# A streaming encoder step with experts: gathers of 96 token rows in place of 128, and an index fill left out

## The chip, the cores and the metric

The kernel runs on one core of a Trainium2 chip. The metric is the device time of one execution in microseconds (us): the median of three runs. TensorE (PE) multiplies matrices, VectorE (DVE) and ScalarE (ACT) work elementwise, GpSimd (POOL) builds constants and issues the indirect DMAs, SyncE (SP) issues the weight loads. All DMAs, whoever issues them, are carried out by the core's 16 DMA engines.

## The reference, cut to what matters

One layer of a hybrid encoder is run over 256 prompt frames and 32 sample frames, 288 tokens of 2048 channels in float32. The first part is a combined projection, stick-breaking attention, a gated recurrence and an output projection, added to the input: this gives `x1`. The second part is the one that the change touches, a hierarchical mixture of experts over `x1`, and after it a final norm:

```python
g_logits = (hf @ wg) + bg                       # 4 groups, one is chosen for each token
sub_sel = sub[chosen group]                     # 4 experts in it, the two best are taken
out = sum over e of combine[:, e] * ((silu(gate_e) * up_e) @ wd[e])
y = rmsnorm(x1 + out, final_norm_g)
```

There are 16 experts in 4 groups. The weights of one expert are 2048 x 1024 and 512 x 2048 floats, 12 MB, and all 192 MB are read once.

## The kernel before, in words

The code is written out engine by engine; each engine's program order is the order of the lines, and semaphores join them. Nothing reorders it.

**The first part** (until about 1147 us) streams 1 MB weight tiles through a ring and writes `x1` for each block of 128 channels. POOL stores `x1` from SBUF to three tensors in DRAM, `x1_low` (channels 0 to 1023), `x1_high` (1024 to 1919) and `x1_tail` (the last 128).

**Routing.** When the last of 16 logit products is done (semaphore `logit_ps`), DVE copies the logits out (L1914, `lgT`), PE transposes and adds them, DVE chooses groups and experts, PE counts ranks, and DVE makes for each group a list of token numbers in `idx`. A group holds at most CAP = 96 tokens in the ordinary path; `idx` has 128 partitions. Partitions 96 to 127 of the column used by the gathers hold zeros, written once by the memset at L1913, so they point at token 0.

**The gathers.** For each of the 4 groups POOL issues indirect DMAs (`rows_in`, L720, L723, L727) that fetch the group's token rows of `x1` from DRAM into `xs`, one token to a partition: 1024 channels from `x1_low`, 896 from `x1_high`, 128 from `x1_tail`. For the first group the tail comes from PE and is not gathered; the store of `x1_tail` (L742) stands right behind its two gathers. PE then spreads `xs[0:96]` to the experts' slots (L1461) and adds it as the residual (L1486); partitions 96 to 127 of `xs` are read by nothing. When the residual is taken, `xs` is free and the next group's gathers go out. Results are written back with indirect DMAs of 96 rows (`rows_out`, L734).

**The weight stream.** SP loads the experts' weights as 192 pieces of 1 MB (`raw`, L580; each 128 partitions of 8 KB) in a fixed order (`STREAM`) into 21 places. The first 17 pieces go out during the end of the first part and the routing. Piece 17 and those after it wait for the routing and for the first gather, since their places lie over `x1` and beside it:

```python
elif n == 17:
    sp.wait_ge(lg_ps, 1)
    sp.wait_ge(x1_out, 16 * len(X1_PARTS) + 16)
    sp.wait_ge(token_ps, 2)
    sp.wait_ge(xs_low_in, 16)
    sp.wait_ge(xs_in, 16)
elif n >= LEAD:
    sp.wait_ge(eh_done, 2 * BEFORE[n] + 2)
```

From piece 21 on each waits until PE has used up what lay in its place. PE consumes the pieces in the same order (`column_pair`, L1435). Once in the stream SP also loads the final norm's gain (L612), one row of 2048 floats copied to 96 partitions, 768 KB. At the very start SP loads the input `x0` in blocks of 96 tokens: two loads of 96 partitions by 8 KB (L482), then one of 64 (L483) and one of 32 partitions (L484).

Of the kernel before, what the change touches and what calls it, by code (L numbers as in the profile page):

```python
# [22 lines left out]
P = 128  # L23
# [21 lines left out]
CAP = 96  # L45
# [63 lines left out]
LAST = (KT - 1) * P  # L109
HALF = D // 2  # L110
# [51 lines left out]
def build(nc, x_prompt, x_sample, x_channels, cache_kT, cache_v, state_conv, state_lru, norm1_g, w_in, conv_w,  # L162
# [9 lines left out]
    def sb(name, shape, dt=F32):  # L172
        size = 2 if dt == BF16 else 4
        for s in shape[1:]:
            size *= s
        here[0] = (here[0] + 31) // 32 * 32
        t = nc.alloc_sbuf_tensor_at(name, shape, dt, offset=here[0])
        here[0] += size
        return t
# [129 lines left out]
    idx = sb("idx", [P, NG, 3], I32)  # L309
# [28 lines left out]
    xs = sb("xs", [P, D])  # L338
# [37 lines left out]
    x1_low = nc.dram_tensor("x1_low", (T, HALF), F32, kind="Internal").ap()  # L376
    x1_high = nc.dram_tensor("x1_high", (T, LAST - HALF), F32, kind="Internal").ap()
    x1_tail = nc.dram_tensor("x1_tail", (T, P), F32, kind="Internal").ap()
# [8 lines left out]
    with ExitStack() as ctx:  # L387
# [249 lines left out]
        def _(pool):  # L637
# [79 lines left out]

            def rows_in(column, tail=True):

                pool.indirect_dma_start(xs[:, 0:HALF], None, x1_low,  # L720
                                        bass.IndirectOffsetOnAxis(ap=idx[:, column, 2:3], axis=0),
                                        bounds_check=T - 1, oob_is_err=False).then_inc(xs_low_in, 16)
                pool.indirect_dma_start(xs[:, HALF:LAST], None, x1_high,  # L723
                                        bass.IndirectOffsetOnAxis(ap=idx[:, column, 2:3], axis=0),
                                        bounds_check=T - 1, oob_is_err=False).then_inc(xs_in, 16)
                if tail:
                    pool.indirect_dma_start(xs[:, LAST:], None, x1_tail,  # L727
                                            bass.IndirectOffsetOnAxis(ap=idx[:, column, 2:3], axis=0),
                                            bounds_check=T - 1, oob_is_err=False).then_inc(xs_in, 16)

            def rows_out(column):
# [6 lines left out]
            pool.wait_ge(x1_out, 16 * len(X1_PARTS))  # L738
            pool.wait_ge(token_ready, 1)
            rows_in(0, False)  # L740
            pool.wait_ge(x1_ready, KT)
            pool.dma_start(x1_tail_v, x1[:, :, LAST:]).then_inc(x1_out, 16)  # L742
            pool.wait_ge(x1_out, 16 * len(X1_PARTS) + 16)
            for g in range(NG):
                if g + 1 < NG:
                    pool.wait_ge(token_ready, g + 2)
                    pool.wait_ge(xs_free, 4 * (g + 1))
                    rows_in(g + 1)
                pool.wait_ge(idx_ready, g + 1)
                pool.wait_ge(yo_ready, 4 * (g + 1))  # L750
                rows_out(g)
            pool.wait_ge(routed, 1)
            n = pool.value_load(cnt_i[0:1, 0:1], min_val=0, max_val=T + ES)
            with pool.If(n > CAP):
                pool.wait_ge(y_out, 32 * NG)
                for nth in range(NG, NG * (1 + len(WINDOWS))):
                    pool.wait_ge(token_ready, nth + 1)
                    rows_in(0)
                    pool.wait_ge(idx_ready, nth + 1)
                    pool.wait_ge(yo_ready, 4 * (nth + 1))  # L760
                    rows_out(0)
                pool.wait_ge(y_out, 32 * NG * (1 + len(WINDOWS)))
# [893 lines left out]
        def _(v):  # L1656
            own = Steps(v, dve_s)
# [252 lines left out]
                                ALU.subtract).then_inc(x1TL_ready, 1)  # L1910

            v.wait_ge(logit_ps, KT)
            own.step(v.memset(idx[CAP:P, :, 2:3], 0))  # L1913
            v.tensor_copy(lgT[:, :], bank[4][0:40, 0:T]).then_inc(lgT_ready, 1)  # L1914
            v.wait_ge(sums_ready, FT * KT)
            v.tensor_reduce(ssq[:, :].rearrange("p (f a) -> p f a", a=1), ssqp[:, :, :], AX.X, ALU.add)\
# [284 lines left out]
```

## Time and profile before

| what | value |
|---|---|
| median of 3 runs | 1638.14 us (1638.13 to 1638.17) |
| the profiled execution's own time | 1639.32 us |
| its span in the trace | 1637.5 us |
| PE busy | 1580.5 us (97%) |
| DVE, ACT, POOL busy | 707.6, 627.8, 141.3 us |
| moved by DMA | 400.04 MB, mean 244 GB/s |
| of it by POOL's queue (software_dynamic) | 2544 packets, 8.85 MB, 1.4% of the engines' time |

The profiled execution took 1.18 us more than the median and 1.82 us more than its span. Times in views are counted from the span's start. PE's busy time is an average over stages with different limits: the share of the 16 DMA engines and the GB/s by stretch of time say more in the last third, where the weights of the experts stream in.

### The profile page before, as it was taken

Reading aid. Unit: us, or ns where it says so; the run is one execution under the profiler, and the core shown is the slowest. Engines: PE = TensorE matmul, PEld = TensorE weight load, DVE = VectorE, ACT = ScalarE, POOL = GpSimd, SP = SyncE. Lnnn points to the kernel's source line nnn. Section 1 sums busy time; section 2 is a strip of 40 time slices with the busy share of each in tenths; the row PEclk is TensorE's granted clock in tenths of the full one; section 3 lists DMA queues with packets and bytes.
Section 4 is the critical chain, followed back from the end, with each engine's and each line's share of the span. In section 5 each row is a group of like instructions: output and inputs, shape, how many; then the busy total and the mean of one; then the engine's idle time right before and its main releaser. Section 6 shows DMA issues by size and latency. Waiting matters only on the chain.

```text
span 1637.5 us, 27781 instructions
## 1 busy us (share of the span) xinstructions
PE 1580.5 (97%) x10825; PEld 1277.9 (78%) x10825; DVE 707.6 (43%) x1120; ACT 627.8 (38%) x1062; POOL 141.3 (9%) x193
## 2 busy tenths in 40 slices
PE   7999999999999999999999999999999999899896
PEld 7999999999999999999999999999533333333221
DVE  5888897434444544444444444654311110210111
ACT  6666666333344444444443333543211211301212
POOL 2544451000000000000000000000000000000000
PEclk9999999999999999999999999999999999999999
DMA  7344344443554455445444447685899999999995
GB/s 221 136 161 155 151 160 176 183 155 154 186 205 154 150 190 189 156 150 183 109 196 156 178 179 212 255 308 201 346 396 416 421 421 421 421 420 422 420 421 238
DMA packets 95545, 400.04 MB, mean 244 GB/s; under 512 B 26368, under 2 KB 45680, under 8 KB 50384
## 3 DMA queue, kind: packets, MB, share of 16 engines
q1 hardware_dynamic: 85312, 385.41, 62.1%
q0 software_dynamic: 2544, 8.85, 1.4%
q10 hardware_dynamic: 7616, 4.79, 0.9%
q8 instruction: 48, 0.79, 0.2%
q14 instruction: 25, 0.20, 0.0%
HBM read 389.51 MB, written 13.43 MB: 246 GB/s over the span
## 4 chain that ended last, share of the span: by engine, by line
PE 78%; DMA 10%; ACT 4%; issue 3%; DVE 3%; POOL 1%; SPq 0%; ACTq 0%; DVEq 0%; POOLq 0%
PE bank L1222 16%; PE bank L1224 16%; PE bank L1223 16%; PE bank L1435 14%; DMA raw<-in_expert_w_up 5%; DMA raw<-in_expert_w_down 4%; PE bank L1461 2%; PE bank L1397 2%; PE bank L1395 2%; PE bank L1396 2%; ACT wH L773 1%; PE bank L1326 1%; PE bank L1486 1%; ACT L839 1%; PE bank L1502 1%
## 5 line engine op out<-in xcount | busy, mean ns | idle before, releaser
L1222 PE MATMUL bank<-hH,wH 128*128 128x288 f32 x1792 | 538.4, 300 | 5.8 <-ACTq L841 2.6
L1224 PE MATMUL bank<-hH,wL 128*128 128x288 f32 x1792 | 531.3, 296 | 0.0
L1664 DVE TENSOR_TENSOR wL<-ring,wH 128x1024 fp32r<-128x1024 f32 x320 | 388.1, 1230 | 330.8 <-ACT wH L773 322.9
L1223 PE MATMUL bank<-hL,wH 128*128 128x288 f32 x1792 | 523.4, 292 | 0.0
L773 ACT ACTIVATE wH<-ring 128x1024 fp32r<-128x1024 f32 x319 | 334.5, 1057 | 478.1 <-PE bank L1224 436.1
L1222 PEld LDWEIGHTS bank<-hH,wH 128*128 128x128 f32 x1792 | 337.3, 188 | 12.4 <-issue 6.5
L1223 PEld LDWEIGHTS bank<-hL,wH 128*128 128x128 f32 x1792 | 341.7, 191 | 0.5 <-issue 0.2
L1224 PEld LDWEIGHTS bank<-hH,wL 128*128 128x128 f32 x1792 | 336.4, 188 | 0.0
L1435 PE MATMUL bank<-raw,hgs 128*64 128x512 f32 x1024 | 244.8, 602 | 20.6 <-DMA raw<-in_expert_w_up 14.8
L1435 PEld LDWEIGHTS bank<-raw,hgs 128*64 128x64 f32 x1024 | 65.4, 136 | 158.0 <-issue 103.1
L1222 PE MATMUL bank<-oH,wH 128*128 128x288 f32 x512 | 151.8, 296 | 0.4 <-DVE oL L1763 0.4
L1224 PE MATMUL bank<-oH,wL 128*128 128x288 f32 x512 | 151.8, 297 | 0.0
L1223 PE MATMUL bank<-oL,wH 128*128 128x288 f32 x512 | 149.3, 292 | 0.0
L1435 PE MATMUL bank<-raw,actT 128*64 128x512 f32 x512 | 124.1, 600 | 7.0 <-DMA raw<-in_expert_w_down 6.6
L2036 DVE SCALAR_TENSOR_TENSOR silu<-bank,es,silu 64x512 f32<-64x512 f32 x16 | 12.1, 756 | 205.0 <-ACT silu L1065 200.8
L1223 PEld LDWEIGHTS bank<-oL,wH 128*128 128x128 f32 x512 | 97.6, 191 | 0.0
L1222 PEld LDWEIGHTS bank<-oH,wH 128*128 128x128 f32 x512 | 96.2, 188 | 1.0 <-DVE oL L1763 0.7
L1224 PEld LDWEIGHTS bank<-oH,wL 128*128 128x128 f32 x512 | 95.9, 187 | 0.0
L1435 PEld LDWEIGHTS bank<-raw,actT 128*64 128x64 f32 x512 | 33.4, 136 | 78.2 <-issue 60.8
L1065 ACT ACTIVATE silu<-bank,es 64x512 f32<-64x512 f32 x16 | 10.9, 681 | 185.3 <-PE bank L1435 185.2
L1397 PE MATMUL bank<-hH,wL 128*128 128x288 f32 x256 | 75.8, 296 | 0.0
L1395 PE MATMUL bank<-hH,wH 128*128 128x288 f32 x256 | 75.7, 296 | 0.0
(312 smaller groups left out, 1457.0 us busy)
## 6 DMA issues: line engine op xcount, KB each, us to landing
raw<-in_expert_w_up SPq DMA_DIRECT2D x128, 1024.0 KB, 26.7
ring<-in_w_in SPq DMA_DIRECT2D x111, 1024.0 KB, 5.2
raw<-in_expert_w_down SPq DMA_DIRECT2D x64, 1024.0 KB, 27.0
ring<-in_w_pb SPq DMA_DIRECT2D x16, 1024.0 KB, 6.8
ring<-in_w_pa SPq DMA_DIRECT2D x16, 1024.0 KB, 6.9
ring<-in_w_o SPq DMA_DIRECT2D x16, 1024.0 KB, 5.2
kcT<-in_cache_k SPq DMA_DIRECT2D x16, 256.0 KB, 2.7
cV<-in_cache_v SPq DMA_DIRECT2D x16, 256.0 KB, 3.0
```

The costliest lines, as they stand in the source:

```text
L773: a.activation(wH[2 * (slot % 2) + half][:, :, :], ring[slot][:, 8 * half:8 * half + 8, :], ACT.Copy).then_inc(hi_ready, 1)
L839: a.activation(gy[:, :], acc[1][:, 0:T], ACT.Gelu_apprx_tanh).then_inc(gy_ready, 1)
L1222: pe.matmul(dst, hi, rH[:, k, :], start=(k == 0), stop=False)
L1223: pe.matmul(dst, hi, rL[:, k, :], start=False, stop=False)
L1224: ins = pe.matmul(dst, lo, rH[:, k, :], start=False, stop=(k == KT - 1))
L1326: pe.matmul(ov[:, TP:T], cV[:, b, kb, :], pS[:, kb * TS:(kb + 1) * TS], start=(kb == 0), stop=False, skip_group_check=True)
L1395: pe.matmul(dst, hi, hH[:, k, :], start=(k == 0), stop=False, skip_group_check=True)
L1396: pe.matmul(dst, hi, hL[:, k, :], start=False, stop=False, skip_group_check=True)
L1397: ins = pe.matmul(dst, lo, hH[:, k, :], start=False, stop=(k == KT - 1), skip_group_check=True)
L1435: ins = pe.matmul(dst[c * ES:(c + 1) * ES, :], w, raw[slot][:, 1024 * half + 512 * c:1024 * half + 512 * (c + 1)], start=first, stop=last)
L1461: return pe.matmul(dst.rearrange("p (e s) -> p e s", e=count), xs[0:CAP, c:c + 2 * P - 1:2], R[:, first:first + count, 0, :].bitcast(F32), ...
L1664: v.tensor_tensor(lo[:, :, :], ring[slot][:, 8 * half:8 * half + 8, :], hi[:, :, :].bitcast(F32), ALU.subtract).then_inc(lo_ready, 1)
```

## The change

The three gathers of a group are issued for the first 96 partitions of `xs` with the first 96 indices, in place of 128. The memset that filled the other 32 indices is gone. All else is as before; so later lines move up by one.

```diff
-                pool.indirect_dma_start(xs[:, 0:HALF], None, x1_low,
-                                        bass.IndirectOffsetOnAxis(ap=idx[:, column, 2:3], axis=0),
+                pool.indirect_dma_start(xs[0:CAP, 0:HALF], None, x1_low,
+                                        bass.IndirectOffsetOnAxis(ap=idx[0:CAP, column, 2:3], axis=0),
                                         bounds_check=T - 1, oob_is_err=False).then_inc(xs_low_in, 16)
-                pool.indirect_dma_start(xs[:, HALF:LAST], None, x1_high,
-                                        bass.IndirectOffsetOnAxis(ap=idx[:, column, 2:3], axis=0),
+                pool.indirect_dma_start(xs[0:CAP, HALF:LAST], None, x1_high,
+                                        bass.IndirectOffsetOnAxis(ap=idx[0:CAP, column, 2:3], axis=0),
                                         bounds_check=T - 1, oob_is_err=False).then_inc(xs_in, 16)
                 if tail:
-                    pool.indirect_dma_start(xs[:, LAST:], None, x1_tail,
-                                            bass.IndirectOffsetOnAxis(ap=idx[:, column, 2:3], axis=0),
+                    pool.indirect_dma_start(xs[0:CAP, LAST:], None, x1_tail,
+                                            bass.IndirectOffsetOnAxis(ap=idx[0:CAP, column, 2:3], axis=0),
                                             bounds_check=T - 1, oob_is_err=False).then_inc(xs_in, 16)
...
             v.wait_ge(logit_ps, KT)
-            own.step(v.memset(idx[CAP:P, :, 2:3], 0))
             v.tensor_copy(lgT[:, :], bank[4][0:40, 0:T]).then_inc(lgT_ready, 1)
```

On POOL, from the last stores of `x1` over the first group's gathers to the second group's (- is before, + is the changed kernel; the second number of a gather is the floats of a row):

```order
 L716 DMA x_high<-x_all 96x3x384
-L720 DMA xs<-x_low,idx 128x1024
-L723 DMA xs<-x_high,idx 128x896
+L720 DMA xs<-x_low,idx 96x1024
+L723 DMA xs<-x_high,idx 96x896
 L742 DMA x_tail<-x_all 96x3x128
-L720 DMA xs<-x_low,idx 128x1024
-L723 DMA xs<-x_high,idx 128x896
-L727 DMA xs<-x_tail,idx 128x128
+L720 DMA xs<-x_low,idx 96x1024
+L723 DMA xs<-x_high,idx 96x896
+L727 DMA xs<-x_tail,idx 96x128
```

No DMA changes its place; each gather has 96 rows, and the third and fourth group's read the same.

On DVE, from the last block of the output projection into the routing, before:

```order
L1909 TENSOR_TENSOR x1TL<-yT,x1TH 128x288
L1913 MEMSET idx 32x4
L1914 COPY lgT<-bank 40x288
L1916 TENSOR_REDUCE ssq<-ssqp 96x3
L1919 RECIPROCAL rstd<-rms 96x3
```

and in the changed kernel:

```order
L1909 TENSOR_TENSOR x1TL<-yT,x1TH 128x288
L1913 COPY lgT<-bank 40x288
L1915 TENSOR_REDUCE ssq<-ssqp 96x3
L1918 RECIPROCAL rstd<-rms 96x3
```

The copy of the logits is now the first instruction behind the wait for them. SP, PE and ACT have the same rows as before.

## Rows read from the trace of the kernel before

**Rows 1.** Busy time by stretch: span, us and (count) by engine, PEclk, DMA share, GB/s
```profile
1147.00:1163.30 16.30, 14.83 (x116) 13.17 (x116) 10.49 (x56) 5.73 (x18) 2.90 (x3) 1.00 0.79 287
1163.30:1165.50 2.20, 2.20 (x13) 0.86 (x10) 0.00 (x0) 0.65 (x3) 0.00 (x0) 1.00 0.53 112
1165.50:1616.80 451.30, 423.68 (x2014) 150.50 (x2010) 59.03 (x116) 72.71 (x162) 14.76 (x15) 1.00 1.01 418
```
**Rows 2.** Chain of waits in the weight stream: start, us, what
```profile
1380.02 10.15 PE bank L1435 x47
1390.17 26.36 DMA raw<-in_expert_w_up
...
1586.55 30.26 DMA raw<-in_expert_w_down
...
1616.85 1.94 PE bank L1435 x8
```
**Rows 3.** Chain of waits from the last logits to the first gather's landing
```profile
1147.88 0.06 DVE idx L1913
1147.94 0.03 issue
1147.97 0.46 DVE lgT L1914
...
1156.23 4.29 DMA xs<-x_low,idx
...
1160.56 2.15 PE bank L1461 x16
```
**Rows 4.** Waits of SP's queue, 1147 to 1170: us, times, longest
```profile
SPq L605 <- DMA xs<-x_low,idx: 13.4, 1, 13.4
SPq L606 <- DMA x_tail<-x_all: 2.7, 1, 2.7
```
**Rows 5.** POOL in order of time: start, us, instruction, idle before it
```profile
1156.23 1.12 POOL L720 DMA_INDIRECT xs<-x_low,idx  x1 [9.81 <-DVE idx L1977]
...
1235.13 1.00 POOL L727 DMA_INDIRECT xs<-x_tail,idx  x1 [0.30 <-issue]
1299.81 0.97 POOL L734 DMA_INDIRECT out<-yo,idx  x1 [63.68 <-ACT yo L1058]
1301.08 0.93 POOL L734 DMA_INDIRECT out<-yo,idx  x1 [0.30 <-issue]
```
**Rows 6.** DMAs of 1156 to 1163: packets of all queues, then POOL's queue alone
```profile
DMA packets 332, 1.37 MB, mean 195 GB/s; under 512 B 64, under 2 KB 80, under 8 KB 304
...
q0 software_dynamic: 288, 1.13, 54.5%
```
**Rows 7.** Stretches with the later gathers, and with the first write-back
```profile
1234.00:1246.00 12.00, 12.00 (x62) 3.92 (x58) 2.14 (x3) 2.26 (x4) 1.82 (x2) 1.00 1.01 416
1343.00:1355.00 12.00, 12.00 (x62) 3.84 (x58) 2.14 (x3) 2.26 (x4) 1.55 (x2) 1.00 1.01 416
1457.00:1469.00 12.00, 10.13 (x50) 3.16 (x46) 2.14 (x3) 2.26 (x4) 1.80 (x2) 1.00 1.01 416
1301.00:1312.00 11.00, 11.00 (x60) 5.09 (x56) 1.38 (x2) 1.14 (x4) 0.93 (x1) 1.00 1.01 419
```
**Rows 8.** Stretches before and in the load of the gain, and without either
```profile
1215.00:1222.00 7.00, 7.00 (x37) 2.50 (x34) 1.17 (x7) 0.00 (x0) 0.00 (x0) 1.00 1.02 422
1222.00:1230.00 8.00, 8.00 (x30) 1.98 (x29) 0.00 (x0) 0.00 (x0) 0.00 (x0) 1.00 1.01 277
...
1260.00:1280.00 20.00, 20.00 (x104) 7.56 (x104) 2.32 (x4) 2.75 (x5) 0.00 (x0) 1.00 1.01 421
```
**Rows 9.** SP in order of time: start, us, the issue of the gain
```profile
1213.42 0.43 SPq L612 DMA_DIRECT2D gain<-in_final_norm_g  x1
```
**Rows 10.** DMA issues: KB each, median us from issue to landing
```profile
gain<-in_final_norm_g SPq DMA_DIRECT2D x1, 768.0 KB, 15.8
...
xs<-x_tail,idx POOLq DMA_INDIRECT x3, 9.4
```
**Rows 11.** Stretches at the start: the loads of the input, then of weights
```profile
3.00:8.00 5.00, 2.37 (x23) 2.37 (x24) 0.00 (x0) 1.36 (x2) 2.33 (x13) 1.00 1.03 256
8.00:12.00 4.00, 4.00 (x63) 4.00 (x61) 1.44 (x2) 2.63 (x4) 0.00 (x0) 1.00 1.03 208
17.00:18.00 1.00, 1.00 (x17) 1.00 (x18) 0.71 (x1) 1.00 (x2) 0.00 (x0) 1.00 1.00 410
```
**Rows 12.** The stretch in which the weight stream runs out
```profile
1614.00:1622.00 8.00, 7.34 (x36) 2.27 (x36) 1.29 (x2) 3.36 (x6) 0.00 (x0) 1.00 0.56 227
```
**Rows 13.** PE in order of time: the second group's first spread, after its gathers
```profile
1246.48 1.21 PE L1461 MATMUL bank<-R,xs 96*128 96x128 f32 x8
```

## The prediction, made before the changed kernel had run

> **What bounds the kernel now.** I read the stretches of busy time first. From 1165.5 to 1616.8 us the DMA engines are busy at a share of 1.01 and move 418 GB/s, with PE busy beside them for 423.68 of 451.30 us [rows 1]. Two resources look full, so the chain of waits has to say which one sets the pace. Up to 1390 us it runs through PE, which lives on the 17 pieces loaded ahead; from 1390.17 on it is a row of waits for `raw`, 26 to 30 us each from issue to landing, the last of them ending at 1616.85 [rows 2]. So the weight stream, which never pauses, sets the end: whatever the DMA engines lose or save at any time after 1165.5 shows in full at the end, also where PE does not wait at that moment. Behind 1616.85 stands work of PE, ACT, DVE and POOL that the change does not touch.
>
> The stream's start hangs on a gate. SP's first issue behind it is held by the landing of the first gather, 13.4 us of waiting, and by 2.7 us more for what lands behind it [rows 4]; until then the engines run short of work, 287 GB/s and then 112 [rows 1]. The gather itself hangs on the routing chain, in which the memset is one link [rows 3].
>
> So there are two places where the change can act: the gate at 1163.3 (once), and three gathers inside the saturated stream.
>
> **The memset.** It starts at 1147.88 and the copy behind it at 1147.97 [rows 3]: 0.06 of work and 0.03 of issue leave the chain, and nothing else was late there (both wait for the same logits). -0.09 us.
>
> **Issuing on POOL.** A gather of 128 rows holds POOL for 1.00 to 1.12 us, a write-back of 96 rows for 0.93 to 0.97 [rows 5]. The store of `x1_tail` stands behind two gathers. Between nothing and -0.2 us; I take -0.1, the middle, since the write-backs are not gathers.
>
> **The first gather's landing.** POOL's queue moves 1.13 MB here (two gathers of 0.524 and 0.459 MB and the store), and the whole core makes 195 GB/s [rows 6]: it is not full. A quarter of the gathers' bytes, 0.246 MB, at that rate would be 1.3 us. The other end: if a 96-row transfer slows by 277/422 as below, the remaining 0.737 MB take 0.737/(195 x 0.66) = 5.7 us in place of 0.983/195 = 5.0, +0.7. The landing itself is 4.29 us after the start, of which 1.12 is issue [rows 3, 5]. I take -0.1: most of that time depends on neither.
>
> **Three gathers in the stream.** Each moves 128 rows of 8 KB, 1.049 MB. The stretches of 12 us that hold them run at 416 GB/s beside 421 without [rows 7, 8]: 5 x 12 = 60 KB lost, 0.14 us. So a gather of 128 rows costs 1.049/421 = 2.49 plus 0.14, 2.6 us of the stream; it is paid by its bytes.
>
> The trace has no gather of 96 rows, but it has loads into 96 partitions, and they are not paid by their bytes. The gain, 768 KB into 96 partitions, is issued at 1213.42 and lands 15.8 us later [rows 9, 10]. From 1222 to 1230 the engines are as busy as ever (1.01) and move 277 GB/s where it was 422 just before [rows 8]: 145 x 8 = 1.16 MB lost, 2.75 us, beside 0.786/421 = 1.87 us for its own bytes. Price 4.6 us. Its source is one row read 96 times, so the rate might be the source's fault. Against that stand the first loads of the kernel: two of 96 partitions with rows all different, then one of 64 and one of 32 partitions. The engines are full (1.03) and move 256 GB/s, then 208, and once weights of 128 partitions flow, 410 [rows 11]. The write-back, which reads 96 partitions of SBUF, loses nothing (419) [rows 7]. So it is writing into fewer than 128 partitions that is dear.
>
> The bounds for a gather of 96 rows (0.786 MB): by bytes alone 1.87 us, -0.62 with the gathers' price by bytes; by the first loads' rate 0.786/256 = 3.07, +0.4 against 2.6; by the gain 4.6, +2.0. I take the gain: same size, same partitions, same stream beside it. 3 x 2.0 = +6.0 us (from -1.9 over +1.3).
>
> The Trainium skill (SBUF — State Buffer, section "Door 1: The DMA port swizzle") says that the partition number selects one of 16 write ports, that 0 to 63 lie on eight of them and 64 to 127 on the other eight. By it 96 rows keep eight ports as loaded as 128 rows do, so that a port-bound stream would gain nothing; the trace's 208 GB/s for 64 and 32 partitions agrees with half the ports, and 277 is lower than that rule alone gives.
>
> **The slowest DMA engine.** A piece is ready when its last engine is done. From 1614 to 1622 the stream runs out at a mean of 227 GB/s [rows 12]: (421 - 227) x 8 = 1.55 MB, 3.7 us by which the last engines trail an even split. If the one 96-partition load in the stream made all of that, three more would add 11 us; if none, 0. I take a quarter, 0.9 per gather (four transfers other than weights in the stream, one of them of this kind): +2.8.
>
> **What is hidden.** A gather that lands later could hold PE at its first spread. The second group's last gather starts at 1235.13, lands 9.4 us later (the median), and the spread begins at 1246.48 [rows 5, 10, 13]: 2 us of slack. Beyond it PE would wait, but its pieces are loaded well ahead there and the stream goes on; I cost it at 0. Were that cover gone, it is the lateness less 2 us.
>
> **Sum.** -0.09 - 0.1 - 0.1 + 6.0 + 2.8 = +8.5 us. The profiled execution, 1639.32 us (1637.5 of span and 1.82 around it), becomes 1647.8; it lies 1.18 us over the median shown, so the median should be 1638.14 + 8.5 = 1646.6 us. Likeliest own range: from +3 (between the first loads' price and the gain's) to +15 (6 + 9), 1641 to 1653.
>
> **Rivals.**
> *The rows are paid by their bytes* (faster). The place is the same three gathers: POOL's queue might split 96 indices so that nothing collides, and the gain's loss be that of its single source row. For it: 128-row gathers are paid by bytes [rows 7]. Against: the first loads [rows 11], and the store of 96 partitions in POOL's queue: 80 packets are under 2 KB and 64 under 512 B [rows 6], so 16 short ones lie between: one to each engine, as 18 pieces of 512 B each leave if eight go into a packet. So POOL's queue seems to deal 96 partitions out six to an engine. Price: -1.9 - 0.3 = -2.2, 1635.9 us; with the first gather's full 1.3 it reaches -3.4. It decides if the stretches with gathers stay at 416 GB/s or more.
>
> *No change in the stream*: eight of the 16 engines keep eight rows each and the others have four, so the fullest engine saves nothing and little is lost. For it: 256 GB/s at the start is less than full but more than half. Against: 277 GB/s beside the gain. Price: the gate alone, -0.3, 1637.9 us. The Trainium skill's rule cited above (SBUF — State Buffer, "Door 1") would bring out this time too; the trace bears it out only for 64 and 32 partitions.
>
> *Worse than the gain*: a gather shares each engine with a weight packet in turn, so its collisions last longer than those of the gain, which all engines reach at about the same time, and the slow engines are the same each time. Price: the bounds' sum, 6 + 11 = +17, 1655 us. Against: 128-row gathers land within 10 us and would have to be several times longer.
>
> **Chances.** Forecast 0.66, by bytes 0.17, no change 0.12, worse 0.05. 0.2% of this kernel is 3.3 us, about what a measurement can tell from no change: slower than 1641.4 is the forecast less its lowest part (0.60) and the worse one, 0.65; faster than 1634.9 only the first rival with the full gate, 0.05; the rest, 0.30, lies within. The range of 8 in 10 leaves out the first rival (0.13 of it) and the top: 1637 to 1653 us.
>
> **What would show it.** In the changed trace: the stretches of 12 us behind each later gather at about 350 to 390 GB/s with a share of 1.0 (the forecast), or at 416 and over (first rival); POOL's queue with about 1 MB less in either case (4 x 32 rows of 8 KB); the last stretch running out over more than 8 us if the slow engines add up; the memset's 0.09 us gone between the logits and `lgT`; the gate within half a us of 1163.3. I am wrong if the gathers keep the stream's rate, and wrong in size if the engines that trail are not those that the gain delays.

## The result and the profile after

The changed kernel takes 1641.74 us (median of 20 runs, 1640.82 to 1643.63) beside 1638.51 for the kernel before on the same chips (20 runs, 1637.62 to 1640.52): a ratio of 1.0021, 95% interval 1.0014 to 1.0027. It is 3.2 us slower. The sign and the place, the weight stream, were forecast; the size was not, 8.5 us had been predicted.

The stretches of busy time of the changed kernel, the three behind the later gathers and the first write-back. They answer to [rows 7]; the columns are as there, DMA share and GB/s last. The fourth group's gathers go out 2 us later than before, at 1457.44, and their stretch goes with them:

```profile
1234.00:1246.00 12.00, 12.00 (x62) 3.98 (x60) 2.14 (x3) 2.26 (x4) 1.90 (x2) 1.00 1.02 354
1343.00:1355.00 12.00, 12.00 (x62) 3.93 (x58) 2.14 (x3) 2.26 (x4) 1.65 (x2) 1.00 1.02 352
1458.00:1470.00 12.00, 9.18 (x48) 2.87 (x42) 2.14 (x3) 2.26 (x4) 2.37 (x3) 1.00 1.02 350
1301.00:1312.00 11.00, 11.00 (x60) 5.10 (x57) 1.38 (x2) 1.14 (x4) 0.94 (x1) 1.00 1.01 419
```

Where 416 GB/s had flowed there are now about 352, though the engines are as busy (1.02) and have fewer bytes to move. The write-back of 96 rows is unchanged at 419. The stretch of the gain is unchanged too (it answers to [rows 8]), and so is a stretch without either:

```profile
1222.00:1230.00 8.00, 8.00 (x30) 2.17 (x30) 0.00 (x0) 0.00 (x0) 0.00 (x0) 1.00 1.01 278
1260.00:1280.00 20.00, 20.00 (x104) 7.43 (x102) 2.32 (x4) 2.75 (x5) 0.00 (x0) 1.00 1.01 421
```

POOL's queue moves 1.03 MB less, on the page of the changed kernel (queue, kind: packets, MB, share of 16 engines), and yet its share of the engines' time stays at 1.4%:

```profile
q0 software_dynamic: 2352, 7.82, 1.4%
```

Around one gather the same shows, and also who loses. In the DMA view of 1230 to 1250, 20 us, the weights' queue (q1) and POOL's (q0) had before

```profile
q1 hardware_dynamic: 1004, 7.31, 88.3%
q0 software_dynamic: 256, 1.05, 13.1%
```

and in the changed kernel

```profile
q1 hardware_dynamic: 940, 6.84, 88.9%
q0 software_dynamic: 208, 0.79, 12.6%
```

Three quarters of the gather's bytes take nearly its whole time, and a weight packet takes longer beside them: 0.889 x 16 x 20 us / 940 = 0.30 us on average, where it was 0.28.

The gate opened a little earlier. SP's queue in order of time shows the first issue behind it, which in the kernel before came at 1163.34:

```profile
1163.03 0.82 SPq L580 DMA_DIRECT2D raw<-in_expert_w_up  x2
```

The last landing that PE waits for, in the chain of waits (start, us, what), lets PE go on at 1620.07 where [rows 2] had 1616.85; behind it the chain is as it was:

```profile
1589.90 30.12 DMA raw<-in_expert_w_down
1620.03 0.04 issue
1620.07 1.94 PE bank L1435 x8
```

So the whole difference, 3.2 us (spans 1640.7 and 1637.5), arises in the weight stream between 1163 and 1620. The time from the first issue behind the gate to the end of that last landing is used below as the length of the stream: 453.5 us before (1163.34 to 1616.81), 457.0 in the changed kernel (1163.03 to 1620.02). That is one execution of each kernel; the runs below with 96 rows in the first gather alone and with skipped rows have 453.3 and 453.7.

The sum from these rows: a gather of 96 rows costs its own 0.786/421 = 1.87 us and (421 - 352) x 12 = 0.83 MB lost beside it, 1.97 us, together 3.84; a gather of 128 rows costs 2.63 [rows 7]. That is +1.2 each, +3.6 for three; the gate gives 0.3 back.

### The profile page after: what moved, and what is told of

Read it like the earlier page. It is cut to its first block, busy times and chain, and to the rows that moved or that the text cites. A ratio compares the mean times of both kernels' runs of the same rounds, so it can differ in the third digit from the quotient of the medians.

```text
span 1640.7 us, 27780 instructions
## 1 busy us (share of the span) xinstructions
PE 1580.6 (96%) x10825; PEld 1277.5 (78%) x10825; DVE 707.7 (43%) x1119; ACT 627.7 (38%) x1062; POOL 141.2 (9%) x193
## 4 chain that ended last, share of the span: by engine, by line
PE 72%; DMA 13%; ACT 5%; issue 5%; DVE 4%; POOL 1%; ACTq 0%; SPq 0%; DVEq 0%; POOLq 0%
PE bank L1222 15%; PE bank L1224 15%; PE bank L1223 15%; PE bank L1435 12%; DMA raw<-in_expert_w_up 7%; DMA raw<-in_expert_w_down 5%; PE bank L1397 2%; PE bank L1461 2%; PE bank L1395 2%; PE bank L1396 2%; ACT wH L773 1%; ACT L839 1%; PE bank L1326 1%; DVE rc L1739 1%; DVE hs L1751 1%
## 5 line engine op out<-in xcount | busy, mean ns | idle before, releaser
L1664 DVE TENSOR_TENSOR wL<-ring,wH 128x1024 fp32r<-128x1024 f32 x320 | 388.0, 1230 | 329.8 <-ACT wH L773 321.5
```

Source lines behind the costliest of these rows:

```text
L1664: v.tensor_tensor(lo[:, :, :], ring[slot][:, 8 * half:8 * half + 8, :], hi[:, :, :].bitcast(F32), ALU.subtract).then_inc(lo_ready, 1)
```

## The experiments

All are built from the kernel before. Each time is beside runs of the kernel before on the same chip, and the interval is of the ratio.

**Which gathers cost: the first, at the gate, or the later ones, in the stream.** In one run only the first group's gathers have 96 rows:

```diff
 def rows_in(column, tail=True):
+    n = P if tail else CAP       # the first group is the one without a tail
-    pool.indirect_dma_start(xs[:, 0:HALF], ... ap=idx[:, column, 2:3] ...
+    pool.indirect_dma_start(xs[0:n, 0:HALF], ... ap=idx[0:n, column, 2:3] ...
```

> The first group's gathers of 96 rows, the three later ones of 128, with the fill of the unused indices kept. Theory A (the cost sits in the saturated weight stream): the stretches behind the later gathers go back to 416 GB/s and the time to that of before, within 0.5 us, since the first gather runs while the DMA engines have nothing else. Theory B (the cost sits at the gate, where the first gather holds the weight stream back): about 3 us slower than before.

Measured: 1637.46 us beside 1638.37, ratio 0.9997 (0.9988 to 1.0006): no difference that shows. Its stretches are those of before:

```profile
1234.00:1246.00 12.00, 12.00 (x63) 4.37 (x60) 2.14 (x3) 2.19 (x4) 0.83 (x1) 1.00 1.01 416
1343.00:1355.00 12.00, 12.00 (x62) 4.37 (x58) 2.14 (x3) 1.96 (x4) 0.50 (x1) 1.00 1.01 416
1457.00:1469.00 12.00, 9.79 (x50) 2.95 (x46) 2.14 (x3) 1.59 (x4) 0.13 (x1) 1.00 1.02 417
```

The other run has it the other way round (`n = CAP if tail else P`):

> The first group's gathers of 128 rows, the three later ones of 96, fill kept. Theory A: all of the change's +3.2 us (3 gathers at about 1.2 us), with the three stretches of 12 us at 350 to 355 GB/s. Theory B: the time of before, within 0.5 us, or a little less by 3 x 0.62 us of bytes.

Measured: 1643.09 us beside 1638.37, ratio 1.0030 (1.0018 to 1.0043), all of the change's loss or a little more; the interval holds its 3.2 us. Its stretches:

```profile
1234.00:1246.00 12.00, 12.00 (x63) 4.31 (x59) 2.14 (x3) 2.26 (x4) 0.76 (x1) 1.00 1.02 345
1343.00:1355.00 12.00, 12.00 (x64) 4.40 (x60) 2.14 (x3) 2.01 (x4) 0.45 (x1) 1.00 1.02 354
1457.00:1469.00 12.00, 10.26 (x51) 3.43 (x52) 2.14 (x3) 2.26 (x4) 2.94 (x3) 1.00 1.02 352
```

Theory B, the gate, falls: the cost sits in the saturated stream alone.

**Fewer rows or another layout.** Both kernels of the result differ in two things at once, the bytes moved and the partitions over which a DMA is spread. This run moves the bytes of the changed kernel in the layout of the kernel before:

```diff
-own.step(v.memset(idx[CAP:P, :, 2:3], 0))
+own.step(v.memset(idx[CAP:P, :, 2:3], int(FAR)))   # 4096: over the bound, the row is skipped
```

> Gathers of 128 indices as before, but the 32 unused ones are filled with a number out of bounds in place of 0, so that the DMA skips these rows: 96 rows are moved, as in the changed kernel, in the layout of 128. Theory A (what costs is that 96 partitions are dealt out six to an engine, not the number of rows): no loss, the stretches at 416 GB/s or a little above, the time that of before or down to 1.9 us less (0.25 of the gathers' bytes), nearer to 0 if the engines of the lower partitions still carry all their rows. Theory C (fewer rows cost as such, for instance by shorter packets): +3 us as in the changed kernel.

Measured: 1638.55 us beside 1638.37, ratio 1.0000 (0.9991 to 1.0009). In the DMA view of 1232 to 1246 POOL's queue has the changed kernel's bytes in the 256 packets of before (the changed kernel has 208), and the stretches keep the rate of before:

```profile
q0 software_dynamic: 256, 0.79, 14.2%
```

```profile
1234.00:1246.00 12.00, 12.00 (x63) 4.39 (x60) 2.14 (x3) 2.18 (x4) 0.74 (x1) 1.00 1.02 415
1343.00:1355.00 12.00, 12.00 (x63) 4.37 (x58) 2.14 (x3) 1.97 (x4) 0.51 (x1) 1.00 1.02 416
1457.00:1469.00 12.00, 9.74 (x50) 3.16 (x48) 2.14 (x3) 2.26 (x4) 1.00 (x1) 1.00 1.02 416
```

So it is the layout: 96 rows spread as 128 lose no more than 128 rows do, 96 rows spread as 96 lose 0.83 MB of the stream. What in the layout does it is not shown: no view names the engine that carried a packet.

Nor does the quarter of bytes left out save anything that shows, though by its bytes it would be 3 x 0.62 us: the interval excludes 1.9 us, and the stream is as long as before, 453.7 us beside 453.5. The time saved turns up at the end, where, by the mean share, engines run out earlier while the last landing does not come sooner. The 8 us around the last landing (1615.91 here, 1616.81 in [rows 12]) move

```profile
1613.00:1621.00 8.00, 7.41 (x36) 2.24 (x36) 1.29 (x2) 3.26 (x6) 0.00 (x0) 1.00 0.38 154
```

where it was a share of 0.56 and 227 GB/s. The Trainium skill (SBUF — State Buffer, section "Door 1: The DMA port swizzle") says that partitions 0 to 63 lie on eight of the 16 SBUF ports and 64 to 127 on the other eight. By it the rows left out unload only the second eight, and a stream that waits for the fullest would gain nothing; the measured 1.0000 and the uneven end agree with it.

**Does the same hold for a plain load?** The prediction had priced the gathers by the gain. Here the gain is loaded to all 128 partitions, a third more bytes:

```diff
-gain = sb("gain", [CAP, D])        ... partition_broadcast(CAP)
+gain = sb("gain", [P, D])          ... partition_broadcast(P)
```

> The kernel before, with the gain loaded to 128 partitions in place of 96 (1 MB in place of 768 KB, the same single source row). Theory A: the load is paid by its bytes, 2.5 us in place of 4.6, so about 2.1 us faster than before, and 1222 to 1230 us goes from 277 to about 420 GB/s. Theory D (the gain is slow since one row is read again and again): 277 GB/s or less stays for a third longer, 0 to 1.5 us slower.

Measured: 1636.66 us beside 1638.37, ratio 0.9991 (0.9982 to 1.0000), 1.7 us faster; the interval just reaches no difference, but the stream is 451.3 us long in place of 453.5. The stretch that ran at 277 GB/s [rows 8] is gone, and so is theory D, the single source row. The second row is the stream running out, which answers to [rows 12]:

```profile
1222.00:1230.00 8.00, 8.00 (x30) 1.96 (x26) 0.00 (x0) 0.00 (x0) 0.00 (x0) 1.00 1.01 420
...
1610.50:1618.50 8.00, 7.37 (x36) 2.27 (x36) 1.29 (x2) 3.30 (x6) 0.00 (x0) 1.00 0.58 237
```

**Both of these.**

> The kernel before with both changes of the two runs before: the gain loaded to 128 partitions, and 128-index gathers whose 32 unused indices are out of bounds. If the gain's load is the only one of the two that the stream pays for by its layout: 1.7 to 2.1 us faster than before, as with the gain alone. If the skipped rows free engine time once no other load leaves the engines at odds: up to 1.9 us more, 4 us faster.

Measured: 1636.47 us beside 1638.23, ratio 0.9988 (0.9979 to 0.9997): the gain's 1.8 us. The interval is too wide to say that there is nothing more, but the length of the stream says it, 451.3 us in this run and in the one before. The skipped rows save nothing here either.

**How the loss goes with the number of rows.** The three later gathers have 64 rows in one run and 112 in another; the first group's keep 128 in both:

```diff
-pool.indirect_dma_start(xs[:, 0:HALF], ... ap=idx[:, column, 2:3] ...
+n = 64 if tail else P           # in the other run 112
+pool.indirect_dma_start(xs[0:n, 0:HALF], ... ap=idx[0:n, column, 2:3] ...
```

> Gathers of 64 rows in all groups (rows 64 to 95 of a group are left out, so tokens there get stale rows: its time alone counts). Layout theory (writing into part of the partitions makes transfers collide, the more the fewer): 64 rows cost no less than 128, the stretches stay well under 416 GB/s, the time 0 to 3 us over that of before. Byte theory: 3 x 1.25 us less than before, 4 us faster.

It says all groups; in the run the three later ones had 64 rows, which are those in the stream. Measured: 1640.38 us beside 1638.23, ratio 1.0015 (1.0006 to 1.0025). Its stretches (the gathers move half the bytes of before):

```profile
1234.00:1246.00 12.00, 12.00 (x60) 3.95 (x58) 2.14 (x3) 2.26 (x4) 1.73 (x2) 1.00 1.02 343
1343.00:1355.00 12.00, 12.00 (x62) 3.92 (x58) 2.14 (x3) 2.26 (x4) 1.53 (x2) 1.00 1.02 359
1457.00:1469.00 12.00, 9.97 (x44) 3.04 (x44) 2.14 (x3) 2.26 (x4) 2.89 (x3) 0.93 1.02 358
```

> The three later gathers with 112 rows (seven to each of 16 engines), the first with 128, fill kept. Layout theory (any split of rows that is not that of 128 partitions collides with the weights' packets): stretches of 12 us at about 350 GB/s, 4 us and more in price each, the time 3 to 4 us over that of before. If only the missing fourth of the partitions counts, half of the loss at 96 rows: stretches at about 385 GB/s, 1 to 2 us over before.

Measured: 1643.91 us beside 1638.85, ratio 1.0037 (1.0024 to 1.0050), the slowest of all. Its stretches, each from about 1 us behind the first issue of its gathers:

```profile
1232.00:1244.00 12.00, 12.00 (x62) 4.06 (x60) 2.14 (x3) 2.26 (x4) 2.23 (x3) 1.00 1.02 343
1341.00:1353.00 12.00, 12.00 (x60) 3.92 (x58) 2.14 (x3) 2.26 (x4) 2.00 (x2) 1.00 1.02 350
1460.00:1472.00 12.00, 8.85 (x46) 2.82 (x42) 2.14 (x3) 2.26 (x4) 2.13 (x3) 1.00 1.01 343
```

The loss beside a gather is nearly the same for all three: (421 - 353) x 12 = 0.82 MB for 64 rows, 0.83 for 96, (421 - 345.3) x 12 = 0.91 for 112. One stretch differs from the next by more than these do (0.74 to 0.94 MB). So the price is about 2 us for not having 128 rows, and the bytes on top of it: 0.524/421 + 1.9 = 3.2 us, 3.8 and 0.918/421 + 2.16 = 4.3. Less the 2.63 of 128 rows and times three that is +1.7, +3.6 and +5.1 us; measured were +2.2, +3.2 (+4.7 in the run that left the first gather at 128 rows, as these two do) and +5.1. The streams are 1.9, 3.5 (4.2) and 5.6 us longer than before. "In between" is the wrong way to think of 112 rows: they cost no less than 96. That they cost more is what the lengths of the streams say, 459.1 beside 457.7 us; the intervals of the two times overlap.

**Why the gain was dearer than a gather.** The gain lost 1.16 MB [rows 8], a gather of 96 rows, with the same bytes, 0.83. Two things differ besides: the gain has one source row, and it goes through SP's queue behind weights, while a gather's packets come from POOL's queue beside them. First 96 different source rows; the gain's values are then not the reference's, so that the time alone counts:

```diff
-sp.dma_start(gain[:, :], final_norm_g ... .partition_broadcast(CAP))
+sp.dma_start(gain[:, :], x_prompt[0, 0:CAP, :])
```

> The kernel before with the gain's 96 partitions loaded from 96 different rows of the input (so the gain's values are not the reference's). If the single source row has no part in the gain's price: 1222 to 1230 us at 277 to 310 GB/s and the time of before. If it has: nearer to the 350 GB/s of the 96-row gathers, and 0.8 us faster.

Measured: 1638.02 us beside 1638.23, ratio 0.9996 (0.9986 to 1.0005):

```profile
1222.00:1230.00 8.00, 8.00 (x30) 2.00 (x29) 0.00 (x0) 0.00 (x0) 0.00 (x0) 1.00 1.01 290
```

(421 - 290) x 8 = 1.05 MB: most of the gain's loss stays without the single source row. Over the 20 us from 1212 the loss is 1.04 MB (369 GB/s), and 1.10 to 1.24 (366 to 359 GB/s) in the seven kernels here in which SP loads the one row to 96 partitions: the source row is worth 0.2 MB at most. Then the gain as it was, but issued from POOL (SP's three lines for it are gone):

```diff
 pool.wait_ge(x1_out, 16 * len(X1_PARTS) + 16)
+pool.wait_ge(eh_done, 2 * SLOT.index(GAIN_SLOT) + 2)
+pool.dma_start(gain[:, :], final_norm_g ... .partition_broadcast(CAP)).then_inc(gain_in, 16)
```

> The kernel before with the gain's load (96 partitions, one source row) issued from POOL's queue, as the gathers are, so that each engine takes its packets in turn with weight packets; it is issued when its place is free, earlier than SP did. If the queue makes the difference between the gain's price (4.6 us by its stretch) and a 96-row gather's (3.8): its stretch loses about 0.8 to 0.9 MB against 421 GB/s in place of 1.16, and the time is 0.8 us less. If the size of rows or the source does: 1.16 MB lost as before and the time of before.

Measured: 1638.19 us beside 1638.23, ratio 0.9998 (0.9989 to 1.0007). POOL issues it at 1194.58, and its stretch is

```profile
1198.00:1206.00 8.00, 8.00 (x46) 4.22 (x47) 0.69 (x1) 2.17 (x8) 0.00 (x0) 1.00 1.01 314
```

(421 - 314) x 8 = 0.86 MB, as much as beside a gather. By the rows the queue sets the two prices apart; the load also goes out 19 us earlier in this run, which was not tried by itself. The 0.8 us that this should save lies within the interval of the time, which therefore says nothing for or against; the stream is 452.8 us long, 0.6 shorter than before. Why a load in SP's own queue loses more was not tried.

**A version that beats both.** The first loads of the input are also of 96 partitions [rows 11]. Widened to 128, beside the wider gain:

```diff
-x0 = sb("x0", [TB, FT, D])
+x0_all = sb("x0", [P, FT, D]); x0 = x0_all[0:TB, :, :]
 for f in range(2):
-    sp.dma_start(x0[:, f, :], xp[:, f, :])
+    sp.dma_start(x0_all[:, f, :], x_prompt[0, TB * f:TB * f + P, :])
```

> The kernel before with the gain loaded to 128 partitions and also the first two loads of the input (96 tokens each) widened to 128 partitions, the other 32 partitions taking the tokens that follow and being read by nothing. Layout theory: beside the 1.8 us of the gain, the two input loads take 2.1 MB at about 400 GB/s, 5.2 us, in place of 1.57 MB at 256, 6.1 us, so up to 1 us more, 2.8 us faster than before. If the start is slow for another reason: 256 GB/s stays, the bytes cost 2 us more, and the gain's 1.8 us is all but lost.

Measured: 1634.53 us beside 1638.85, ratio 0.9974 (0.9964 to 0.9983), 4.3 us faster, more than the 2.8 that were expected (the interval begins at 2.8). The first stretch of [rows 11] and the gain's:

```profile
3.00:8.00 5.00, 2.36 (x23) 2.37 (x24) 0.00 (x0) 2.34 (x4) 2.33 (x13) 1.00 1.03 421
1222.00:1230.00 8.00, 8.00 (x29) 2.02 (x30) 0.00 (x0) 0.00 (x0) 0.40 (x1) 1.00 1.01 419
```

In place of 256 GB/s the input now comes at 421, with a third more bytes, and in the list of DMA issues it lands sooner (KB each, median us to landing; before 768 KB and 7.5 us):

```profile
x<-in_x_prompt SPq DMA_DIRECT2D x2, 1024.0 KB, 6.2
```

The stream is 2.0 us shorter than before, as with the gain alone. At the start ACT takes up the third block of the input 1.6 us sooner, where at most 1 had been expected; ACT in order of time has here

```profile
12.25 1.91 ACT L783 ACTIVATE xn<-x 96x2048 f32<-96x2048 f32 x1 [1.18 <-DMA x<-in_x_sample]
```

and in the kernel before

```profile
13.86 1.91 ACT L782 ACTIVATE xn<-x 96x2048 f32<-96x2048 f32 x1 [1.10 <-DMA x<-in_x_sample]
```

The other 0.7 us lies within the interval.

## Why the prediction was right in sign and wrong in size

*What bounds the kernel*: right. The end moved by what the stream lost, also where PE did not wait at that moment.

*Memset, POOL's issue and the first landing*: -0.3 us together were forecast, and the gate opened 0.31 us earlier (1163.34 to 1163.03). The sum came out, its split only in part. Of the memset's 0.09 us 0.07 shows, but the last add ahead of the logits came 0.07 us later (1146.89 in place of 1146.82), so that the gather starts at 1156.23 in both kernels and the 0.31 arises behind that. POOL's issue gave the 0.1 that was forecast (the store behind the gathers starts at 1158.60 in place of 1158.69). The first gather's landing, forecast at -0.1, took longer, 4.44 in place of 4.29 us:

```profile
1156.23 4.44 DMA xs<-x_low,idx
```

What SP then waited for the store, the last to open the gate, went from 2.7 us [rows 4] to 2.3, and there the other 0.2 lies:

```profile
SPq L605 <- DMA xs<-x_low,idx: 13.5, 1, 13.5
SPq L606 <- DMA x_tail<-x_all: 2.3, 1, 2.3
```

From the start of the first gather to the first issue behind the gate it is 6.7 and 6.8 us in the two kernels with 96 rows there, 7.0 to 7.3 in the ten with 128. The time of the run with 96 rows in the first gather alone shows no difference, as is to be expected of a term of that size.

*Three gathers in the stream, +2.0 each*: this step was mis-sized. The mechanism, that writing into fewer than 128 partitions is dear, stands: the run with skipped rows and the gain on 128 partitions show it from both sides, and 64 and 112 rows bear it out. But the price was taken from a load in SP's queue, 4.6 us, and a gather in POOL's queue costs 3.84: +1.2 each. The gain issued from POOL loses 0.86 MB in place of 1.16, which points to the queue. The prediction called the gain's row the nearest and did not see that its queue was not the gathers'; it had even set down, among the rivals, that a gather takes turns with weight packets, and had expected more loss from it, not less. In the sum, +3.6 us stands where +6.0 stood.

*The slowest engine, +2.8*: this step failed; the term should have been about nothing. The stream runs out at 227 GB/s over its last 8 us before [rows 12], at 237 without the gain's misplaced load, and in the changed kernel, with three more such loads, at

```profile
1617.00:1625.00 8.00, 7.37 (x38) 2.12 (x36) 1.29 (x2) 3.15 (x5) 0.00 (x0) 1.00 0.59 240
```

(421 - 240) x 8 = 1.45 MB, 3.4 us, where it was 3.7. The trailing of the last engines is not made by these loads and does not add up from them. The quarter taken for it came from a count of the transfers in the stream that are not weights, four with one of this kind; no row tied the trailing to any of them. What makes the trailing was not tried.

*What is hidden*: right. The spread of the second group starts at 1246.69 where it started at 1246.48 [rows 13], and PE's only wait for `xs` is 0.8 us at the first gather.

*The rivals*: payment by bytes falls with the stretches; no change in the stream falls for 96 rows spread as 96, and is what happens for 96 rows spread as 128; the worse one falls with the 352 GB/s.

With the two steps as measured, -0.3 + 3.6 - 0.3 (the stream's end) = +3.0 us, beside 3.2. The measured time lies inside the stated range of 1637 to 1653 us; that owes more to the width of the range than to the sum, whose two large terms both came out too high.

## What to carry to other kernels

In this kernel a load into SBUF beside a stream that fills the DMA engines did best with 128 partitions, even where a quarter of the rows is thrown away: the kernel with gathers of 128 rows takes 3.2 us less than that with 96, and widening three plain loads, one in the stream and two at the start, gave 4.3 us. Where bytes in such a stream look like the cost, look at GB/s in a stretch beside the engines' share: here a full share at a low rate (1.02 and 352 GB/s) went with the shape of the transfer, not with its size. When an unseen operation is priced by a seen one, the queue that it goes through belongs to what must be alike. And a term taken as a quarter of something whose cause is unknown is a guess: here it made a third of the sum.

## What the runs showed of the hardware

- Beside the weight stream (421 GB/s), a gather spread over 64, 96 or 112 partitions loses 0.74 to 0.94 MB of the stream (359 to 343 GB/s over 12 us), whatever its rows; one over 128 loses 0.06 MB (416 GB/s over 12 us). How the rows are dealt to the engines, and so why, is open. The write-back of 96 rows, which reads SBUF, loses nothing like it (419).
- An index out of bounds skips its row (0.79 MB in place of 1.05 for a group's gathers) and leaves the number of packets, 256, and the stream's rate, 415 to 416 GB/s, as they were.
- The Trainium skill (DMA: Bandwidth & Descriptors, section "Rules for kernel authors") gives 128 partitions as the shape for maximum bandwidth; the stretch of the gain agrees, with 277 and 420 GB/s for 96 and 128 partitions.
- One source row read 128 times into 128 partitions is no slower than weights (420 GB/s).
- The same load of 96 partitions lost 1.16 MB from SP's queue and 0.86 from POOL's, 19 us earlier (one run of the latter). The mechanism is open.
